# A hybrid GLA and FoX decoder block: other sections first, and the shift's correction in another order

## The chip, the cores and the metric

The kernel runs on one core of one Trainium2 chip. The metric is the device time of one execution in microseconds. The kernel before took 1892.07 us (median of 3 runs, 1889.34 to 1896.68).

## The reference

The block has 256 tokens of width 2048 and one layer. What matters here:

```
mod = silu(c) W_ada + b_ada -> shift1, scale1, gate1, shift2, scale2, gate2
h   = RMSNorm(x) * (1 + scale1) + shift1
proj = h @ w_in          # gq, gk, gv, gg, a_low, fq, fk, fv, f_logit, gate_a, gate_b
branch A: gated linear attention (GLA), 4 heads of 256 keys and 512 values, chunks of 64
branch B: forgetting attention (FoX), 16 heads of 128, softmax with cumulative log-forget bias
x += gate1 * ((sigmoid(gate_a) * (o_A W_A) + sigmoid(gate_b) * (o_B W_B)) W_out)
x += gate2 * (relu(h2 W_1)^2 W_2),  h2 = RMSNorm(x) * (1 + scale2) + shift2
out = RMSNorm(x)
```

All is float32. Since h is a sum, `h @ W = (RMSNorm(x) * (1 + scale1)) @ W + shift1 @ W`; the second product is one row that is the same for all tokens.

## The kernel before

**Weights in units.** Every product with a weight matrix is cut into sections of 512 columns, and each section into 8 units of 256 rows (2 x 128). A unit is 512 KB of float32. There are 608 units, numbered g. For each, SyncE's queue loads `raw` (a ring of 5 buffers), ScalarE copies it to the upper plane `whi` (`hi(g)`, line 701) and VectorE computes the rest `wlo` (`lo(g)`, line 1156), both in rings of 4. TensorE (`token_unit`, line 1734) then does 12 matmuls: 2 token tiles, 2 row blocks, and 3 products (upper x upper, upper x rest, rest x upper) which together keep float32's accuracy. `hi(g)` waits until TensorE has finished unit g - 4. In program order ScalarE and VectorE convert unit g + 3 when they come to the work of unit g (`LEAD = 3`). A load into a raw buffer waits until the stream entry 5 places before it has been used, and the queue is in order.

**Sections.** The order is written out in lists at the top: HEAD (three sections, units 0 to 23), FOX (12 sections, units 24 to 119, in four loops `it` of 24 units), GLA (9 sections, 120 to 191), MIX (gates and branch projections, 192 to 319), OUT (320 to 351), FF (352 to 607). A qk section is 256 columns of gq beside 256 of gk; one unit is two DMAs with 1 KB runs. All other units are one DMA with 2 KB runs. Section n of the attention is transposed after its last unit (`turn`), and the small products of heads, decays and scores stand between units at fixed places.

**The head.** While the first 64 pieces of w_ada (`first`, 512 KB each; scale1 and shift1) stream in, the head's units are computed on activations in which the shift is still missing. `LOAD_AT` says after which piece the loads of units 0 to 26 are issued. `P_LAST` are the last pieces of the four groups; after each, 8 small matmuls (line 1702) turn the accumulated row into columns. The later groups give the shift, which ScalarE (`shift_hi`, line 688) and VectorE (`shift_lo`, 1147) add to hT, 16 row blocks; units from 24 on use the shifted hT. Line 592 loads the `small` columns of w_in in short runs.

**Rides.** What else must be loaded travels between the units: `RIDE_AT[g]` gives the piece that VectorE uses in the work of unit g (`ada`, lines 1244 to 1266), and which is loaded behind unit g + 3. ("a", (m, k)) is piece k of 16 of modulation part m: VectorE accumulates it in `acc`, and at `MOD_AT` TensorE sums over the partitions (lines 1642 and 1644), VectorE takes the result (`mod`). ("w", j) is one of 24 pieces that give the missing row shift1 @ W of the three head sections: 16 pieces with a row block of gv and gg together (`accv`), 8 pieces of qk with two row blocks (`accq`, line 1217, again in 1 KB runs). At `SHIFT_AT` (0, 1, 2) TensorE sums them (`shift_sum`), VectorE adds the row to gv, to gg, or the columns to gq and gk (`shift_add`), and s_wadd counts that. ScalarE's silu of gg (`shift_silu`) follows. `ride_all()` plans all this: every third unit from unit 25, from unit 48 on every second unit until the w pieces are through, then two units and three in turn. Its last modulation rides are on units 317 to 347; a fixed group follows at 360 to 390.

**Order around the change.** After the head ScalarE does `shift_hi` of blocks 8 to 15 and then `hi(27)`. In the first FOX loop come the small forget and decay products (units 35 to 44), and `decay_evac` at unit 45 empties `bT` out of the banks, one of which all sums use. In `fox_scores(0)` (unit 48) the queries, keys and the log sums meet. The second norm (lines 1553 to 1564) stands between OUT and FF; within it the conversions of units 355 to 357 are placed (`NORM2_UNITS`), and only from unit 355 on do the loops of FF convert ahead again; the rides of units 352 to 354 would be used behind the norm.

Of the kernel before, what the change touches and what calls it, by code (L numbers as in the profile page):

```python
# [38 lines left out]
HEAD = [("gg", 0), ("gv", 0), ("qk", 0)]  # L39
FOX = [(what, it) for it in range(4) for what in ("fq", "fk", "fv")]  # L40
# [90 lines left out]
G_SHIFT = G_FOX + 24  # L131
SHIFT_AT = {}
# [25 lines left out]
def ride_all():  # L158

    g, m, k, j, n, free = G_FOX + 1, 0, 0, 0, 0, 0  # L160
    while m < 6:
        if G_SHIFT <= g and j < SHIFTS and (n % 3 < 2 or g < free):
            RIDE_AT[g] = ("w", j)
            j += 1
            if j == KT:
                SHIFT_AT[g + 3], SHIFT_AT[g + 5] = 0, 1
            if j == SHIFTS:
                SHIFT_AT[g + 3] = 2
        elif g >= free:
            RIDE_AT[g] = ("a", (m, k))  # L170
            k += 1
            if k == KT:
                at = g + 3
# [5 lines left out]
        g += 3 if g < G_SHIFT else 2 if j < SHIFTS or n % 2 else 3  # L179
# [48 lines left out]
for _pos, (_kind, _what) in enumerate(STREAM):  # L228
    _loads = 2 if _kind == "g" and UNITS[_what][0][0] == "qk" or _kind == "w" and _what >= KT else 1
    LANDED.append((LANDED[_pos - RING] if _pos >= RING else 0) + 16 * _loads)  # L230

def build(nc, x, c, w_ada, b_ada, g_norm1, w_in, w_gla_a_up, b_gla_a, g_gla_out, b_fox_f,
# [112 lines left out]
    accq = at("accq", [P, NB], gs + 4096)  # L345
# [183 lines left out]
    with nc.Block() as block:  # L529
# [3 lines left out]
        def _(sp):  # L533
# [19 lines left out]
            def load(pos):  # L553
# [16 lines left out]
                elif kind == "w" and what < KT:  # L570
                    both = w_in_v[:, what, C_GV:C_GV + 2 * (C_GG - C_GV)].rearrange("p (a n) -> p a n", a=2)
                    sp.dma_start(r[:], both[:, :, 0:NB]).then_inc(s_raw[pos % RING], 16)
                else:
                    parts = source(what if kind == "g" else UNIT[("qk", 0), what - KT])
# [82 lines left out]
        def _(act):  # L657
# [80 lines left out]
            def fox_stage(it, u):  # L738
# [4 lines left out]
                if u == 8:  # L743
                    stage(("fq", it), fqk_tok)
                if u == 11:
                    if it:
                        act.wait_ge(s_qk, 4 * it)
                    take_turned(("fq", it), ((fq, FSC),))
# [5 lines left out]
            def shift_silu(g):  # L754

                if SHIFT_AT.get(g - 1) == 1:
                    act.wait_ge(s_wadd, 2)
# [153 lines left out]
            for kt in range(8, KT):  # L911
                shift_hi(kt)

            for it in range(4):
                for u in range(24):
                    hi(G_FOX + 24 * it + u + LEAD)
                    if it == 0 and u == 5:
                        stage(("qk", 0), qk_tok)
# [6 lines left out]
                    if it == 0 and u == 8:  # L925
                        take_turned(("qk", 0), ((gq[0], GSC), (gk[0], 1.0)))
# [16 lines left out]
            for it in range(1, 4):  # L943
                for u in range(24):
                    hi(G_GLA + 24 * (it - 1) + u + LEAD)
                    if u == 0 and it == 1:
# [122 lines left out]
        def _(dve):  # L1069
# [127 lines left out]
            for kt in range(8, KT):  # L1197
                shift_lo(kt)

            def shift_piece(j, pos):  # L1200
# [3 lines left out]
                if j == 0:  # L1204

                    dve.wait_ge(s_bt, 4)
                if j < KT:
                    rows = [(accv[:], r[:], j, 2)]
                else:
                    rows = [(accq[:], r[:, k, :], KU * (j - KT) + k, 1) for k in range(KU)]  # L1210
# [8 lines left out]
            def shift_add(g):  # L1219
# [5 lines left out]
                if n < 2:  # L1225
# [840 lines left out]
```

## Time and profile before

| | us |
|---|---|
| median of 3 runs | 1892.07 |
| profiled execution | 1887.05 |
| its span | 1885.3 |
| TensorE busy (matmuls) | 1841.0, 98% |
| VectorE busy | 1227.0, 65% |
| ScalarE busy | 848.3, 45% |
| transfers, mean | 234 GB/s |

Matmuls are pipelined, so a busy TensorE is not one at its peak: a matmul of 0.39 us starts every 0.23. Idle time of an engine is told with what ended it. The transfer share is the mean busy share of 16 DMA engines. The granted clock is in shares of 2.4 GHz.

### The profile page before, as it was taken

What the parts mean: (1) busy time and instruction counts of PE and PEld (TensorE: products, weight loads), DVE (VectorE), ACT (ScalarE), POOL (GpSimd) and SP (SyncE); (2) the same over time, 40 slices, a digit from 0 to 9 for tenths busy, and PEclk for the clock granted to TensorE, in tenths of its full rate; (3) what the DMA queues carried; (4) which work ended last, traced back from release to release, by engine and by line L of the source; (5) the groups of instructions that cost most, each with busy time, mean ns of one, the idle gap of its engine ahead of it and who ended that gap; (6) DMA issues with size and microseconds to landing.
All of it is one profiled execution on the core that took longest, in us unless ns stands there. A gap on an engine that the chain in (4) does not pass through costs nothing.

```text
span 1885.3 us, 21717 instructions
## 1 busy us (share of the span) xinstructions
PE 1841.0 (98%) x8369; PEld 1487.4 (79%) x8369; DVE 1227.0 (65%) x1369; ACT 848.3 (45%) x1075; POOL 17.3 (1%) x40
## 2 busy tenths in 40 slices
PE   6999999999999999999999998999999999999998
PEld 2667888888877888888888886888888888888886
DVE  5886666677666677667666777775555555555555
ACT  4345555454544445334334455443344444444443
POOL 1000000000000000000000000000000000000000
PEclk9999999999999999999999999999999999999999
DMA  9997698899996997899899884886666666666663
GB/s 382 361 330 236 188 227 268 237 219 269 207 222 207 239 259 237 243 258 309 272 253 277 268 295 144 268 276 205 194 186 188 189 196 184 188 193 190 189 189 124
DMA packets 216943, 441.50 MB, mean 234 GB/s; under 512 B 18565, under 2 KB 39141, under 8 KB 216458
## 3 DMA queue, kind: packets, MB, share of 16 engines
q1 hardware_dynamic: 215448, 436.57, 77.8%
q10 hardware_dynamic: 1138, 3.50, 0.5%
q8 instruction: 67, 1.10, 0.2%
q14 instruction: 34, 0.28, 0.0%
q0 software_dynamic: 256, 0.05, 0.0%
HBM read 437.92 MB, written 2.10 MB: 233 GB/s over the span
## 4 chain that ended last, share of the span: by engine, by line
PE 83%; DMA 8%; DVE 5%; issue 2%; ACT 1%; SPq 1%; POOL 0%; ACTq 0%; DVEq 0%; POOLq 0%
PE ps L1734 77%; DMA first<-in_w_ada 4%; DMA raw<-in_w_in 3%; PE ps L1718 1%; DVE wlo L1156 1%; DVE acch L1128 1%; ACT whi L701 1%; PE ps L1837 1%; DVE acc L1266 1%; DMA raw<-in_w_ada 0%; PE ps L1642 0%; PE ps L1644 0%; PE ps L1834 0%; PE ps L1889 0%; DVE xT L1560 0%
## 5 line engine op out<-in xcount | busy, mean ns | idle before, releaser
L1156 DVE TENSOR_TENSOR wlo<-raw,whi 128x1024 fp32r<-128x1024 f32 x604 | 738.6, 1224 | 584.0 <-ACT whi L701 581.6
L701 ACT ACTIVATE whi<-raw 128x1024 fp32r<-128x1024 f32 x604 | 639.2, 1060 | 949.0 <-PE ps L1734 703.6
L1734 PE MATMUL ps<-whi,hT 128*128 128x512 f32 x2304 | 739.2, 396 | 4.1 <-DVE wlo L1156 4.1
L1734 PEld LDWEIGHTS ps<-whi,hT 128*128 128x128 f32 x2304 | 435.2, 189 | 110.4 <-issue 12.1
L1734 PE MATMUL ps<-wlo,hT 128*128 128x512 f32 x1152 | 450.7, 391 | 0.0
L1734 PE MATMUL ps<-whi,obT 128*128 128x512 f32 x1280 | 402.3, 392 | 3.4 <-DVE wlo L1156 2.1
L1734 PE MATMUL ps<-whi,oaT 128*128 128x512 f32 x1248 | 389.0, 390 | 0.0
L1734 PEld LDWEIGHTS ps<-whi,obT 128*128 128x128 f32 x1280 | 241.2, 188 | 54.7 <-DVE wlo L1156 2.8
L1734 PEld LDWEIGHTS ps<-whi,oaT 128*128 128x128 f32 x1248 | 234.3, 188 | 49.0 <-issue 0.5
L1734 PEld LDWEIGHTS ps<-wlo,hT 128*128 128x128 f32 x1152 | 217.9, 189 | 44.8 <-issue 1.2
L1734 PE MATMUL ps<-wlo,obT 128*128 128x512 f32 x640 | 249.8, 390 | 0.0
L1734 PE MATMUL ps<-wlo,oaT 128*128 128x512 f32 x624 | 242.8, 389 | 0.0
L1266 DVE SCALAR_TENSOR_TENSOR acc<-raw,cond,acc 128x1024 f32<-128x1024 f32 x120 | 153.4, 1278 | 0.3
L1734 PEld LDWEIGHTS ps<-wlo,obT 128*128 128x128 f32 x640 | 120.6, 188 | 25.2 <-issue 0.7
L1734 PEld LDWEIGHTS ps<-wlo,oaT 128*128 128x128 f32 x624 | 117.2, 188 | 24.6 <-issue 0.5
L1128 DVE SCALAR_TENSOR_TENSOR acch<-first,cond,acch 128x512 f32<-128x512 f32 (+1 forms) x60 | 59.4, 990 | 15.8 <-DMA first<-in_w_ada 10.0
L1692 PE MATMUL ps<-first,cond 128*1 128x512 f32 x66 | 35.5, 651 | 7.7 <-DMA first<-in_w_ada 7.7
L1525 DVE TENSOR_TENSOR rt<-ps,gate 128x512 f32<-128x512 f32 x40 | 27.4, 685 | 9.5 <-PE ps L1734 9.5
L1529 DVE TENSOR_TENSOR xl<-xl,rt 128x512 f32<-128x512 f32 x40 | 27.7, 692 | 4.5 <-DVE rt L1525 0.5
L1692 PEld LDWEIGHTS ps<-first,cond 128*1 128x1 f32 x66 | 4.0, 85 | 24.5 <-issue 14.7
L1573 DVE TENSOR_TENSOR t<-t 128x512 f32<-128x512 f32 x32 | 20.6, 684 | 0.0
L1579 DVE TENSOR_TENSOR oaT<-ps,oaT 128x512 fp32r<-128x512 f32 x32 | 20.5, 683 | 0.0
(236 smaller groups left out, 801.1 us busy)
## 6 DMA issues: line engine op xcount, KB each, us to landing
raw<-in_w_ff SPq DMA_DIRECT2D x256, 512.0 KB, 4.2
raw<-in_w_in SPq DMA_DIRECT2D x240, 512.0 KB, 6.4
raw<-in_w_ada SPq DMA_DIRECT2D x128, 512.0 KB, 5.4
first<-in_w_ada SPq DMA_DIRECT2D x64, 512.0 KB, 13.0
raw<-in_w_in SPq DMA_DIRECT2D x80, 256.0 KB, 6.4
raw<-in_w_proj_fox SPq DMA_DIRECT2D x32, 512.0 KB, 5.9
raw<-in_w_proj_gla SPq DMA_DIRECT2D x32, 512.0 KB, 5.5
raw<-in_w_out SPq DMA_DIRECT2D x32, 512.0 KB, 5.5
```

Of the source, the lines that this page charges most:

```text
L701: nc.scalar.activation(parts(g)[0][:], raw[POS_G[g] % RING][:], ACT.Copy).then_inc(s_hi, 1)
L1128: V.scalar_tensor_tensor(b[:, c], a[:, c], cond[:, k:k + 1], bih[:] if k == 0 else b[:, c], ALU.mult, ALU.add).then_inc(s_ada, 2)
L1156: V.tensor_tensor(rest[:], raw[POS_G[g] % RING][:], top[:].bitcast(F32), ALU.subtract).then_inc(s_lo, 1)
L1266: V.scalar_tensor_tensor(acc[:], raw[pos % RING][:].rearrange("p k n -> p (k n)"), cond[:, k:k + 1], acc[:], ALU.mult, ALU.add).then_inc(s ...
L1525: V.tensor_tensor(rt[:, t, :], ps[bank(name, t)][:], gate[:, cols], ALU.mult).then_inc(s_bk[bank(name, t)], 1)
L1529: V.tensor_tensor(xl[:, t, cols], xl[:, t, cols], rt[:, t, :], ALU.add).then_inc(s_x2, 1)
L1573: V.tensor_tensor(t5[:, t, :], t5[:, t, :], t5[:, t, :], ALU.mult).then_inc(s_act, 1)
L1579: V.tensor_tensor(oaT[:, 4 * b:4 * b + 4, 1, t * P:t * P + P], ps[bank(("up", n), t)][:].rearrange("p (k n) -> p k n", k=4), oaT[:, 4 * b: ...
L1692: T.matmul(ps[6][0:1, :], cond[:, k:k + 1], first[p % FRING][:, 0:NB], start=(p == p0), stop=(p == p1)).then_inc(s_adp, 1)
L1718: i = T.transpose(ps[bank(name, t)][:, k * P:k * P + P], src[:, t, k * P:k * P + P], ident[:])
L1734: i = T.matmul(ps[bank(name, t)][:], src[:, kt, hl, tk], w[:, k, :], start=(kt == 0 and n == 0), stop=(kt == KT - 1 and n == 2))
L1837: i = T.matmul(ps[4][:, c0:c0 + keys], fq[:, j, b * P:b * P + P], fk[:, j, 0:keys], start=False, stop=True, skip_group_check=True)
```

## The change

The head's third section becomes ("fq", 0), and ("qk", 0) takes its place as the first section of FOX, computed with the shifted activations. The corrections follow: now fq is corrected (8 pieces, first in order, one DMA each), and gv and gg after it. The pieces of fq ride on units 25 to 42, its sum stands at unit 46, in front of `fox_scores(0)`; gv and gg are summed at 113 and 115. The modulation pieces begin at unit 28, with one ride on five units up to 43, then on every second unit up to 119, on every third up to 191, and then two and three in turn, up to unit 318; the next group is at 324 to 354. Every sum stands 4 units behind its last piece instead of 3. `hi(27)` and `lo(27)` stand behind block 11 of the shift instead of behind block 15.

```diff
-HEAD = [("gg", 0), ("gv", 0), ("qk", 0)]
-FOX = [(what, it) for it in range(4) for what in ("fq", "fk", "fv")]
+HEAD = [("gg", 0), ("gv", 0), ("fq", 0)]
+FOX = [("qk", 0), ("fk", 0), ("fv", 0)] + [(what, it) for it in range(1, 4) for what in ("fq", "fk", "fv")]
...
-G_SHIFT = G_FOX + 24
-SHIFT_AT = {}
+SHIFT_Q = (25, 27, 30, 32, 35, 37, 40, 42)
+SHIFT_AT = {46: 0}
...
-    g, m, k, j, n, free = G_FOX + 1, 0, 0, 0, 0, 0
+    for j, g in enumerate(SHIFT_Q):
+        RIDE_AT[g] = ("w", j)
+    g, m, k, j, n, free = 28, 0, 0, UG, 0, 0
     while m < 6:
-        if G_SHIFT <= g and j < SHIFTS and (n % 3 < 2 or g < free):
+        if g >= G_FOX + 24 and j < SHIFTS and (n % 2 == 0 or g < free):
             RIDE_AT[g] = ("w", j)
             j += 1
-            if j == KT:
-                SHIFT_AT[g + 3], SHIFT_AT[g + 5] = 0, 1
             if j == SHIFTS:
-                SHIFT_AT[g + 3] = 2
+                SHIFT_AT[g + 4], SHIFT_AT[g + 6] = 1, 2
         elif g >= free:
             RIDE_AT[g] = ("a", (m, k))
             k += 1
             if k == KT:
-                at = g + 3
+                at = g + 4
...
-        g += 3 if g < G_SHIFT else 2 if j < SHIFTS or n % 2 else 3
+        g += 5 if g < 43 else 2 if g < G_GLA else 3 if g < G_MIX or n % 2 else 2
...
-    accq = at("accq", [P, NB], gs + 4096)
+    accq = at("accq", [P, NB], rm + 12288)
...
             for kt in range(8, KT):
                 shift_hi(kt)
+                if kt == 11:
+                    hi(G_FOX + LEAD)
...
-                if n < 2:
+                if n == 0:
+                    dve.wait_ge(s_bt, 4)
+                    V.tensor_scalar(wcol[:], ps[7][:, 0:4], FSC, None, ALU.mult).then_inc(s_wcol, 1)
+                    dve.wait_ge(s_wcol, 1)
...
+                    for j in range(4):
+                        i = V.tensor_scalar(fq[:, j, :], fq[:, j, :], wcol[:, j:j + 1], None, ALU.add)
                     i.then_inc(s_wadd, 1)
                     return
...
+                name, dst = ((("gv", 0), gv[0]), (("gg", 0), gg[0]))[n - 1]
...
                 if n == 0:
+                    pe.wait_ge(s_wadd, 1)
                     pe.wait_ge(s_rowcum, 128)
```

The waits on s_wadd follow the new order (`gla_values` 2 instead of 1, the silu 3 instead of 2; `gla_decayed` no longer has one).

## Rows read from the trace of the kernel before

**Rows 1.** the page's part 4, the chain that ended last, by engine.

```profile
PE 83%; DMA 8%; DVE 5%; issue 2%; ACT 1%; SPq 1%; POOL 0%; ACTq 0%; DVEq 0%; POOLq 0%
```

**Rows 2.** waits of TensorE: us in total, times, longest.

```profile
PE ps L1692 <- DMA first<-in_w_ada: 7.7, 4, 3.3
...
PE ps L1642 <- DVE acc L1266: 3.5, 1, 3.5
```

**Rows 3.** table of stretches: us, PE, PEld, DVE, ACT, POOL busy, clock, transfer share, GB/s.

```profile
58.00:77.00 19.00, 17.96 (x80) 12.58 (x78) 13.91 (x15) 4.29 (x6) 0.00 (x0) 1.00 1.01 326
77.00:108.00 31.00, 30.70 (x112) 19.93 (x112) 29.32 (x33) 15.93 (x27) 0.00 (x0) 0.94 1.04 396
150.00:165.00 15.00, 15.00 (x64) 12.32 (x64) 11.37 (x12) 7.06 (x8) 0.00 (x0) 0.89 0.93 299
504.00:560.00 56.00, 55.38 (x273) 44.42 (x271) 37.85 (x46) 25.89 (x34) 1.69 (x1) 1.00 0.98 224
560.00:575.00 15.00, 11.13 (x43) 9.09 (x44) 10.82 (x16) 5.95 (x9) 0.00 (x0) 0.77 0.77 248
```

**Rows 4.** timeline of TensorE and its weight loads: start, us, instruction, idle before.

```profile
77.30 1.02 PE L1692 MATMUL ps<-first,cond 128*1 128x512 f32 x2 [1.34 <-DMA first<-in_w_ada]
...
127.76 1.02 PE L1692 MATMUL ps<-first,cond 128*1 128x512 f32 x2 [2.88 <-DMA first<-in_w_ada]
...
149.81 0.50 PE L1734 MATMUL ps<-whi,hT 128*128 128x512 f32 x1 [2.99 <-DVE wlo L1156]
...
560.34 0.19 PEld L1734 LDWEIGHTS ps<-whi,hT 128*128 128x128 f32 x1 [1.38 <-DVE wlo L1156]
...
566.91 1.36 PEld L1642 LDWEIGHTS ps<-ones,acc 128*128 128x128 f32 x6 [3.96 <-DVE acc L1266]
```

**Rows 5.** chain in order of time, 500 to 582 us: start, us, what.

```profile
501.87 5.51 PE ps L1734 x24
...
507.45 1.07 ACT whi L701
...
547.94 8.91 DMA raw<-in_w_in
...
565.58 1.29 DVE acc L1266
...
566.91 3.57 PE ps L1642 x16
...
570.48 4.37 PE ps L1734 x12
...
574.86 1.94 PE ps L1889 x40
```

**Rows 6.** timeline of ScalarE in the head and around unit 46.

```profile
100.75 1.06 ACT L701 ACTIVATE whi<-raw 128x1024 fp32r<-128x1024 f32 x1 [2.05 <-DMA raw<-in_w_in]
...
104.65 1.06 ACT L701 ACTIVATE whi<-raw 128x1024 fp32r<-128x1024 f32 x1 [2.05 <-DMA raw<-in_w_in]
...
119.17 1.06 ACT L701 ACTIVATE whi<-raw 128x1024 fp32r<-128x1024 f32 x1 [2.09 <-DMA raw<-in_w_in]
...
125.20 1.06 ACT L701 ACTIVATE whi<-raw 128x1024 fp32r<-128x1024 f32 x1 [4.17 <-DMA raw<-in_w_in]
...
144.25 1.31 ACT L688 ACTIVATE hT<-xT,modc 128x256 fp32r<-128x256 f32 x3 [6.35 <-DVE modc L1135]
...
147.46 1.98 ACT L701 ACTIVATE whi<-raw 128x1024 fp32r<-128x1024 f32 x2
...
219.27 2.04 ACT L810 ACTIVATE bT<-ps 128x512 f32<-128x512 f32 x4
```

**Rows 7.** group of VectorE's accumulations of one 512-column row.

```profile
L1217 DVE SCALAR_TENSOR_TENSOR accq<-raw,modc,accq 128x512 f32<-128x512 f32 x15 | 11.2, 749 | 0.3
```

**Rows 8.** timeline of VectorE after the second norm; the page's part 6.

```profile
1176.68 4.63 DVE L1156 TENSOR_TENSOR wlo<-raw,whi 128x1024 fp32r<-128x1024 f32 x4 [0.47 <-ACT whi L701]
...
raw<-in_w_ff SPq DMA_DIRECT2D x256, 512.0 KB, 4.2
```

More of the change, by code:

```diff
@@ L228 @@
 for _pos, (_kind, _what) in enumerate(STREAM):
-    _loads = 2 if _kind == "g" and UNITS[_what][0][0] == "qk" or _kind == "w" and _what >= KT else 1
+    _loads = 2 if _kind == "g" and UNITS[_what][0][0] == "qk" else 1
     LANDED.append((LANDED[_pos - RING] if _pos >= RING else 0) + 16 * _loads)
@@ L569, in load @@
                                  ).then_inc(s_raw[pos % RING], 16)
-                elif kind == "w" and what < KT:
-                    both = w_in_v[:, what, C_GV:C_GV + 2 * (C_GG - C_GV)].rearrange("p (a n) -> p a n", a=2)
+                elif kind == "w" and what >= UG:
+                    both = w_in_v[:, what - UG, C_GV:C_GV + 2 * (C_GG - C_GV)].rearrange("p (a n) -> p a n", a=2)
                     sp.dma_start(r[:], both[:, :, 0:NB]).then_inc(s_raw[pos % RING], 16)
                 else:
-                    parts = source(what if kind == "g" else UNIT[("qk", 0), what - KT])
+                    parts = source(what if kind == "g" else UNIT[("fq", 0), what])
                     n = NB // len(parts)
@@ L747, in fox_stage @@
                         act.wait_ge(s_qk, 4 * it)
-                    take_turned(("fq", it), ((fq, FSC),))
+                        take_turned(("fq", it), ((fq, FSC),))
+                    else:
+                        take_turned(("qk", 0), ((gq[0], GSC), (gk[0], 1.0)))
                 if u == 16:
@@ L754, in shift_silu @@
             def shift_silu(g):
-                if SHIFT_AT.get(g - 1) == 1:
-                    act.wait_ge(s_wadd, 2)
+                if SHIFT_AT.get(g - 1) == 2:
+                    act.wait_ge(s_wadd, 3)
                     nc.scalar.activation(gg[0][:], gg[0][:], ACT.Silu).then_inc(s_silu, 1)
@@ L1198, in _ @@
                 shift_lo(kt)
+                if kt == 11:
+                    lo(G_FOX + LEAD)
             def shift_piece(j, pos):
@@ L1203, in shift_piece @@
                 dve.wait_ge(s_raw[pos % RING], landed(pos))
-                if j == 0:
+                if j == UG:
                     dve.wait_ge(s_bt, 4)
-                if j < KT:
-                    rows = [(accv[:], r[:], j, 2)]
+                if j < UG:
+                    rows = [(accq[:], r[:, k, :], KU * j + k, 1) for k in range(KU)]
                 else:
-                    rows = [(accq[:], r[:, k, :], KU * (j - KT) + k, 1) for k in range(KU)]
+                    rows = [(accv[:], r[:], j - UG, 2)]
                 for n, (acc_, w, kt, inc) in enumerate(rows):
@@ L1450, in _ @@
                     g = G_FOX + 24 * it + u
-                    lo(g + LEAD)
+                    if it or u:
+                        lo(g + LEAD)
                     mod(g)
@@ L1657, in shift_sum @@
                     pe.wait_ge(s_wadd, shifts)
-                if n < 2:
-                    i = T.matmul(ps[7][:], ones[:], accv[:, n, :], start=True, stop=True)
+                if n:
+                    i = T.matmul(ps[7][:], ones[:], accv[:, n - 1, :], start=True, stop=True)
                 else:
@@ L1936, in _ @@
                     if it == 0 and u == 7:
-                        turn(("qk", 0), qk_tok)
+                        turn(("fq", 0), fqk_tok)
                     if u == 10:
-                        turn(("fq", it), fqk_tok)
+                        turn(("fq", it) if it else ("qk", 0), fqk_tok)
                     if u == 18:
```

33 lines of the change are left out of this document (13 added, 20 removed).

## The prediction

> **What bounds the kernel now.** I read the profile in this order: shares and the chain that ended last, the waits of TensorE, tables of stretches, and the chain and timelines of the stretches where it stood.
> The chain is TensorE for 83%, transfers for 8%, VectorE for 5% [rows 1]. A weight unit is 12 matmuls; 24 of them take 5.51 us [rows 5], so a unit costs 2.73 us at full clock and 608 units 1660 us. What can be won lies where TensorE waits or runs at the lower of its two clock levels. Its waits by name are few: 7.7 us for `first` pieces, 3.5 us for one modulation sum [rows 2].
> Two places hold them. *The head* (until 150 us): the transfers are full (share 1.04, 396 GB/s between 77 and 108 us [rows 3]) and TensorE stands 1.34 us at 76, 2.88 us at 124.9 for a `first` piece and 2.99 us before unit 27 [rows 4]. *The first loop of GLA*: between 504 and 560 us transfers arrive at 224 GB/s with a share of 0.98 [rows 3] and land 8.9 us after the issue [rows 5]; the planes get late, and at last the weight loads stand 1.38 us before unit 151 and 3.96 us before the sum of unit 152 [rows 4]. Then the clock is at its 1.2 GHz level for a while (0.77 over 560 to 575 us [rows 3]); 12 matmuls take 4.37 us instead of 2.73 and the sum's 16 take 3.57 [rows 5].
> All durations are of one execution of 1887.05 us (span 1885.3, 1.75 around it). The median of the runs is 1892.07; I take the difference found off that median.
>
> **The change part by part.**
> *1. Section qk leaves the head, fq enters.* A qk unit is two DMAs in 1 KB runs, an fq unit one in 2 KB runs. Price of the short runs: in the transfer-full head ScalarE's copies come every 3.90 us (100.75 to 104.65) for two `first` pieces and a unit; the two copies around a qk unit (119.17 to 125.20) are 6.03 us apart [rows 6], 2.1 us more. The stretch of 58 to 77 us, where the other qk units are loaded, has 326 GB/s against 396 [rows 3]: 19 x 326 = 6.19 MB would have needed 15.6 us, so 3.4 us are lost over three to four units, about 1.0 each. I take 1.1 per unit, the cheaper and broader of the two (an isolated interval contains other lateness). The head has 8 qk units before and 3 after (units 24 to 26 are loaded before the last pieces): 5 x 1.1 = 5.5 us of transfers less. TensorE has no other room there: between its gaps it is filled by units and its row products of `first`. So the gain is at most the gaps, 1.34 + 2.88 = 4.2, plus the clock lost in 77 to 108 us (0.94 [rows 3]: 31 x 0.06 = 1.9). I take 4.5 us; bounds 0 (VectorE becomes the limit at once: it is busy 29.3 of 31 us there [rows 3]) and 6.1.
> *2. Unit 27's conversion goes ahead of four shift copies.* The eight copies run from 144.25 to 147.46, 0.4 us each, and the conversion stands behind them [rows 6]. Four fewer are 1.6 us off the 2.99 us gap [rows 4]. Bounds 0 (the transfer is not there yet) and 3.0. I take 1.6. VectorE's order moves alike; unit 30 is the first to need the copies that are now behind.
> *3. Rides.* I counted the ride units of both plans. Units 24 to 47 carry 13 rides where they had 8; 48 to 119 one on every second unit in both; 120 to 191 every third unit (24) where there were five in twelve (30); after that five in twelve in both, 6 units later, so that the last modulation rides sit on units 348 to 354 instead of up to 347.
> *3a. The first loop of GLA.* From the conversion of unit 137 to that of 151, 14 units and 6 rides came in 49.4 us (507.45 to 547.94 + 8.91 in the chain [rows 5]), 2.47 us a transfer. After the change three rides lie there: 17 x 2.47 = 42.0 us. TensorE needs 38.2 us for 14 units and about 5 for GLA's head work (scores 1.94 [rows 5], a turn 0.9, values some 2), 43. So the planes keep pace even if the transfers stay as slow, and the three units of lead (8.2 us) are not used up. What goes is 1.38 + 3.96 idle, 1.9 in the sum (3.57 against 1.7) and 1.6 in unit 152: 8.8 us. Nothing is late next: the sum now stands four units behind its last piece, and the planes of a unit are issued by VectorE behind that piece. I take 8.5; bounds 3 (the idle time of the sum alone, when lateness returns at another unit) and 8.8.
> *3b. The first loop of FOX.* Five more rides, and qk's short runs on units 24 to 31. A ride of a modulation costs VectorE 1.28 us [rows 5], one of fq two rows of 0.75 [rows 7]; VectorE is busy 11.4 of 15 us in the tightest stretch, 150 to 165 [rows 3], so one ride more fits. Later in this loop TensorE has small products beside the units, which gives transfers room; only units 28 to 34 are tight. There seven units and five rides come while TensorE needs 20 us (7 x 2.73 and a turn of 0.9), and at 1.32 us a transfer (524 KB at 396 GB/s) they take 15.8, plus 4 x 1.1 for the short runs: 20.2. That is level, with no plane in hand. I take 0.5; bounds 0 and 22 (rival C).
> *3c. The sum at unit 46* waits for the evacuation of `bT`, which ends at 219.27 + 2.04 = 221.31 [rows 6]. It follows a conversion of 1 us that the end of unit 44 released, so TensorE ends unit 45 at 218.3 + 2.73 = 221.0 and stands some 0.5 us with the hand-over; bounds 0 and 3. The corrections themselves are as many as before: three sums, with the additions on VectorE beside TensorE. The first attention scores wait for this correction two units later: 5.4 us, while it needs about 2.
> *3d. The start of the feed-forward part.* Rides of units 352 and 354 are issued by VectorE only after its norm loop, at 1176.2 us. Two things stand behind them: the four conversions `lo` that began at 1176.68 [rows 8], first 2 x 1.28 later; and in the ring of five buffers the loads of units 359 and, on the same queue, 360 to 362, which until now had landed long before. Load 359 goes out at 1177.5, lands 4.2 us later [rows 8], and ScalarE and VectorE need 2.3 for it: 1184.0, against 1181.1 when TensorE wants it. With the pieces' sum ahead of unit 358 late as well, all within this, the lateness at unit 359 is 2.9 less what the median hides in a shorter landing. I take 2.0; bounds 0 and 4.
> *4. Sums a unit on.* Only one sum waited (3.5 us [rows 2], counted in 3a): 0 beyond that. Eight short-run pieces less among the rides of 99 to 119, 8 x 1.1 us of transfers: TensorE does not wait there, 0. The silu of gg moves from unit 101 to 116, with its table load; ScalarE has room in both, 0. If that cover were gone it would cost 2.3.
> Sum: 4.5 + 1.6 + 8.5 - 0.5 - 0.5 - 2.0 = 11.6. That makes 1875.4 of the profiled execution, and 1892.07 - 11.6 = 1880.5 of the median.
>
> *A rule against part 1.* The Trainium skill, "DMA: Bandwidth & Descriptors", Specifications, gives 512 B as the smallest transfer for line rate. By it 1 KB runs cost nothing extra, the 5.5 us of transfers would not exist, and the sum would be 7.1 instead of 11.6 (rival A). The trace speaks against it with 326 against 396 GB/s [rows 3].
>
> **Rivals.**
> *A. The head gains nothing from the shorter transfers.* For: TensorE and VectorE are themselves nearly full there (30.7 and 29.3 of 31 us [rows 3]). Against: both stand for `first` pieces exactly after the qk loads [rows 4]. 1880.5 + 4.5 = 1885.
> *B. The stall of the GLA loop only moves.* The bytes are the same, and five more rides come early; slow transfers (full share at little over 200 GB/s) occur in FOX too. Then 3a gives 0.5: 1888.5. Against: FOX's units cost TensorE 3.2 us with its attention work, and no wait of TensorE falls there [rows 2].
> *C. Slower: the first loop of FOX starves.* Place: units 28 to 34, entered without any plane in hand. If the transfers there have the price of the slow stretch (524 KB at 224 GB/s = 2.34 us [rows 3]), 12 transfers take 28.1 + 4.4 = 32.5 us, TensorE's work 20: 12.5 us of standing, and the clock at its lower level over 20 us costs 10 more: 1880.5 + 22.5 = 1903. It decides from about 1.8 us a transfer on; below that the lateness is under 6 us. Against: before, this stretch ran at 299 GB/s with a share of 0.93 [rows 3], so it was not at the transfers' limit.
> *D. More is won.* Head 6.1, unit 27 3.0 with the clock kept up over 150 to 165 (0.89 [rows 3], 1.6), 3a 8.8, nothing for 3b to 3d: 19.5 less, 1872.5.
>
> **Chances.** Forecast 0.50 (own range 1876 to 1886), A 0.17, B 0.13, C 0.10, D 0.10. A measurement of this kernel tells about 0.5% (9.5 us) from no change, so faster means under 1882.6: three quarters of the forecast's share and D, 0.48. Slower means over 1901.5: C, 0.09. Within: 0.43. The range 1872 to 1893 leaves out C and the ends of D.
>
> **What would show it.** 1: no wait of TensorE for `first` at 76 and 125 us, and the last head sum 4 us earlier. 2: the gap before unit 27 at 1.4. 3a: no idle TensorE and full clock between units 137 and 153. 3b: waits on `lo` between 145 and 165 us. 3d: a wait of TensorE on `lo` at unit 358 or 359, loads of w_ff issued only after the norm loop. The forecast is wrong if the head's end does not move or if waits on `lo` of more than 5 us in all stand elsewhere.

## The result and the profile after

The changed kernel takes 1886.86 us (median of 14 runs, 1882.35 to 1890.21), the kernel before in the same comparisons 1890.95 (14 runs, 1888.71 to 1896.68). The ratio is 0.9974 (95% interval 0.9965 to 0.9984): 4 to 5 us faster, where 11.6 were forecast. The profiled execution took 1890.05 us, with a span of 1888.3; that single execution is 3.0 us longer than the one of before, though the medians stand the other way. So the same kernel was run again (e1, 5 runs): 1883.63 us, 7.9 less than the 1891.52 of the kernel before beside it, ratio 0.9959 (0.9947 to 0.9971), span 1881.1. Both profiles are read below. Ratios leave out runs in a slower state; there was one, a run of e3 with 4786.47 us.

The chain by engine and the waits of TensorE after the change (us in total, times, longest), against [rows 1, 2]:

```profile
PE 90%; DMA 3%; DVE 3%; SPq 1%; issue 1%; ACT 1%; POOL 0%; POOLq 0%; DVEq 0%; ACTq 0%
```

```profile
PE ps L1741 <- DVE wlo L1162: 8.0, 8, 2.2
...
PE ps L1725 <- ACT fqk_tok L724: 4.0, 1, 4.0
PE ps L1699 <- DMA first<-in_w_ada: 3.9, 2, 3.3
...
PE ps L1651 <- DVE acc L1273: 1.0, 1, 1.0
...
PE ps L1669 <- issue: 0.5, 1, 0.5
```

The kernel before had this line for the lower planes:

```profile
PE ps L1734 <- DVE wlo L1156: 6.2, 4, 3.0
```

The wait for `first` has halved and the 3.5 us wait for a modulation sum is gone. The lower planes are waited for eight times now in place of four, 8.0 us in all in place of 6.2. New is the 4.0 us wait for `fqk_tok`, the copy of the head's fq section out of the banks; ScalarE makes it behind the conversion of unit 32, which is late. The table of stretches, against [rows 3] (us, busy of PE, PEld, DVE, ACT, POOL, clock, transfer share, GB/s):

```profile
58.00:77.00 19.00, 19.00 (x84) 13.10 (x82) 13.28 (x15) 4.24 (x4) 0.00 (x0) 1.00 1.04 401
77.00:108.00 31.00, 29.56 (x115) 18.93 (x113) 29.09 (x33) 16.12 (x28) 0.00 (x0) 1.00 1.03 383
150.00:165.00 15.00, 8.55 (x37) 6.40 (x35) 8.60 (x10) 6.15 (x7) 0.00 (x0) 0.90 0.92 262
186.00:205.00 19.00, 19.00 (x62) 12.90 (x61) 10.54 (x14) 12.70 (x14) 0.00 (x0) 0.82 0.46 141
504.00:560.00 56.00, 56.00 (x288) 45.75 (x287) 36.34 (x49) 26.09 (x36) 1.15 (x1) 1.00 0.94 192
560.00:575.00 15.00, 15.00 (x76) 12.27 (x75) 12.36 (x17) 9.59 (x12) 0.00 (x0) 1.00 0.77 261
```

Both places that were to be won show it: 401 GB/s at 58 to 77 us and full clock in the head, and no idle time and full clock in 504 to 575. But between 150 and 165 us TensorE is busy 8.55 of 15 us, where it was busy all of them. The timeline of TensorE in the changed kernel shows what it waits for (start, us; idle before and its cause in brackets):

```profile
89.63 0.50 PE L1741 MATMUL ps<-whi,hT 128*128 128x512 f32 x1 [1.31 <-DVE wlo L1162]
...
144.51 0.50 PE L1741 MATMUL ps<-whi,hT 128*128 128x512 f32 x1 [1.39 <-DVE wlo L1162]
...
153.05 0.50 PE L1741 MATMUL ps<-whi,hT 128*128 128x512 f32 x1 [2.23 <-DVE wlo L1162]
...
163.30 1.97 PE L1725 MATMUL ps<-ident,fqk_tok 128*128 128x128 f32 x8 [3.95 <-ACT fqk_tok L724]
...
1174.55 0.50 PE L1741 MATMUL ps<-whi,obT 128*128 128x512 f32 x1 [1.36 <-DVE wlo L1162]
...
1178.62 1.12 PE L1651 MATMUL ps<-acc,ones 128*128 128x512 f32 x2 [1.01 <-DVE acc L1273]
...
1183.67 0.50 PE L1741 MATMUL ps<-whi,obT 128*128 128x512 f32 x1 [0.87 <-DVE wlo L1162]
```

To see where time comes and goes I took the start of the same matmuls in each trace and their difference to before (us, minus is earlier):

| kernel | last head sum (142.1) | turn behind unit 31 (162.4) | turn of fk (205.3) | first FOX scores (226.3) | GLA scores, loop 1 (518.2) | loop 2 (574.8) | end of OUT (1152.0) | first turn in FF (1193.1) |
|---|---|---|---|---|---|---|---|---|
| changed | -3.7 | +0.9 | +6.8 | +8.5 | +7.8 | -0.5 | -0.3 | +3.0 |
| e1, changed again | -3.9 | -0.7 | +1.1 | +2.8 | +2.1 | -6.3 | -6.8 | -4.2 |
| e12, before again | +2.6 | +2.6 | +5.8 | +5.8 | +5.8 | +6.9 | +7.6 | +7.6 |

Of the head's gain only 0.4 to 0.6 us is there at the head sum before the last (at 107.97 us before, 107.56 and 107.41 now): the wait at 76 us is gone, but the 1.31 us at 89.63, for a lower plane, are new. The other 3.3 us come behind it, where the kernel before stood 2.88 us for `first`.

Between 162 and 205 us two executions of one kernel differ by 3 to 4 us. The stretch of 186 to 205 us has the granted clock at 0.82 in the changed kernel's profile above and in that of e12, so part of it at the 1.2 GHz level. In e1 190 to 200 us has 1.00, and from the turn at 172.53 us to that of fk nothing is lost. Elsewhere the traces of one kernel agree within 3 us, so I judge each step within its own stretch.

The account of e1: head -3.9; +4.9 from there to 205 us; +1.7 in the stretch with the sum at unit 46, of which 0.7 comes back by 518 us; -8.3 in GLA's first loop; -0.5 until the end of OUT; +2.6 at the start of FF; together -4.2, the difference of the spans. The 4.9 are large against the forecast, as part 2 gave 1.6 in them: 6.5 us are lost by something else. Some 1.7 of them come after the standing itself, by the clock: from the turn behind unit 31 to the next one e1 takes 10.8 us, the kernel before 9.1, and over 160 to 170 us e1 has the clock at 0.83:

```profile
160.00:170.00 10.00, 8.25 (x33) 7.03 (x34) 8.07 (x9) 6.71 (x10) 0.00 (x0) 0.83 0.82 276
```

From the last head sum to the turn behind unit 31, e1 takes 23.5 us, the first profile of the changed kernel 24.9, and e5, which has the same work there, 25.2; the kernel before took 20.3 (e12 20.4, and e14, its equal there, 18.8). The loss is in every execution, its size within some 2 us. The experiments therefore ask above all what these are.

### The profile page after: what moved, and what is told of

Its sections match the earlier page's. It is cut to its first block, busy times and chain, and to the rows that moved or that the text cites. A ratio compares the mean times of both kernels' runs of the same rounds, so it can differ in the third digit from the quotient of the medians.

```text
span 1888.3 us, 21707 instructions
## 1 busy us (share of the span) xinstructions
PE 1844.3 (98%) x8369; PEld 1487.0 (79%) x8369; DVE 1226.0 (65%) x1368; ACT 848.0 (45%) x1075; POOL 17.7 (1%) x40
## 4 chain that ended last, share of the span: by engine, by line
PE 90%; DMA 3%; DVE 3%; SPq 1%; issue 1%; ACT 1%; POOL 0%; POOLq 0%; DVEq 0%; ACTq 0%
PE ps L1741 83%; DMA raw<-in_w_in 2%; PE ps L1725 1%; DMA first<-in_w_ada 1%; DVE wlo L1162 1%; PE ps L1845 1%; DVE acch L1134 1%; PE ps L1699 1%; SPq L577 0%; ACT whi L701 0%; SPq L592 0%; PE ps L1897 0%; PE ps L1709 0%; PE ps L1649 0%; PE ps L1651 0%
## 5 line engine op out<-in xcount | busy, mean ns | idle before, releaser
L1741 PEld LDWEIGHTS ps<-wlo,oaT 128*128 128x128 f32 x624 | 117.2, 188 | 24.5 <-issue 0.5
```

Of the source, the lines that this page charges most:

```text
L1741: i = T.matmul(ps[bank(name, t)][:], src[:, kt, hl, tk], w[:, k, :], start=(kt == 0 and n == 0), stop=(kt == KT - 1 and n == 2))
```

## The experiments

All edits are made on the changed kernel, unless said otherwise. Differences are to before, at the matmuls of the table above.

**e1, the changed kernel again.** No edit.

> The changed kernel once more. It tells how much of the profiled loss in the first FOX loop (13.8 us from the start of unit 27 to the first attention scores) is there in every execution. Theory (the loads behind unit 27 starve, always): the last head sum near 138.4 us, three or more waits of TensorE on lo between 144 and 160 us, the first scores near 234 us; 0.997 of the kernel before. Rival (chance: the low clock between 190 and 205 us, 4.8 us of it, came once): the scores at 229 to 231 us.

Measured: 1883.63 us (0.9959) and the row above. The losses before 162 us and at FF stayed, the one at 186 to 205 us went: it isn't the change's.

**e2, long runs.** Units 24 to 31 in one transfer of 512 neighbouring columns; the keys of GLA's first head are then wrong.

```diff
...
+        if (what, it) == ("qk", 0):
+            return [w_in_v[:, ks, C_GQ:C_GQ + NB]]
```

> Changed: units 24 to 31 read 512 columns that lie together (one DMA, 2 KB runs) in place of 256 of gq and 256 of gk, so the attention of GLA's first head gets other keys. Theory S (the short runs in the tight stretch are the cost): the waits between 144 and 164 us vanish, 10 to 12 us less than the changed kernel, 0.991 of before. Rival L (the load of the small columns holds SyncE's queue): 4.4 us of transfers fewer at most, the conversions of 28 and 29 hardly earlier, 2 to 5 us less. Rival R (the five more rides): 2 to 5 us less as well.

Measured: 1877.7 us, 0.9927 (0.9915 to 0.9939). The turn behind unit 31 at -5.7, the first scores at -3.9, where e1 has -0.7 and +2.8. The two transfers of these units are worth 5 to 6.6 us.

**e4, rides later.** The 14 rides of units 25 to 47 on units 31 to 47.

```diff
-SHIFT_Q = (25, 27, 30, 32, 35, 37, 40, 42)
+SHIFT_Q = (31, 33, 34, 36, 37, 39, 40, 42)
+FIRST_A = (32, 35, 38, 41, 44, 47)
...
```

> Changed: the 14 rides up to unit 47 lie on units 31 to 47 instead of 25 to 47, so none is loaded among the units 28 to 33; all else from unit 49 on is as in the changed kernel. Theory R (the denser rides are the cost): the waits between 144 and 164 us vanish, 8 to 12 us less than the changed kernel. Theories S and L: four transfers of 1.3 to 2 us fewer ahead of unit 32: 3 to 6 us less, and the wait for unit 28 at the head's end (1.3 to 2.6 us) stays.

Measured: 1878.82 us, 0.9932 (0.992 to 0.9945); turn at -6.3, scores at -3.3. With the split transfers but without the rides between them the loss is gone too: 18.0 us from the last head sum to the turn, 18.2 in e2. So the loss takes both; the two edits together weren't run. ScalarE's conversions show the arrival of the units. In e1, units 29 to 31 (`hi` of a unit starts when its transfer has landed):

```profile
149.30 1.06 ACT L701 ACTIVATE whi<-raw 128x1024 fp32r<-128x1024 f32 x1 [3.70 <-DMA raw<-in_w_in]
152.69 1.06 ACT L701 ACTIVATE whi<-raw 128x1024 fp32r<-128x1024 f32 x1 [2.32 <-DMA raw<-in_w_in]
157.55 1.06 ACT L701 ACTIVATE whi<-raw 128x1024 fp32r<-128x1024 f32 x1 [3.80 <-DMA raw<-in_w_in]
```

and in e4, without rides between them, units 29 to 31 and the first of fk:

```profile
146.99 1.06 ACT L704 ACTIVATE whi<-raw 128x1024 fp32r<-128x1024 f32 x1 [1.54 <-DMA raw<-in_w_in]
150.39 1.06 ACT L704 ACTIVATE whi<-raw 128x1024 fp32r<-128x1024 f32 x1 [2.34 <-DMA raw<-in_w_in]
153.25 1.06 ACT L704 ACTIVATE whi<-raw 128x1024 fp32r<-128x1024 f32 x1 [1.79 <-DMA raw<-in_w_in]
154.53 1.06 ACT L704 ACTIVATE whi<-raw 128x1024 fp32r<-128x1024 f32 x1 [0.23 <-DMA raw<-in_w_in]
```

A split unit comes 2.9 to 3.4 us behind the one before it, the first unit of fk behind the last of them 1.3 us. The forecast had 2.4 (1.32 + 1.1) for a split unit.

**e3, without the small columns.** The `small` transfers left out; forget and decay logits are then wrong.

```diff
...
-                    sp.dma_start(small[:, :, 0:RANK], w_in_v[:, :, C_LOW:C_LOW + RANK]).then_inc(s_small, 16)
-                    sp.dma_start(small[:, :, 32:32 + FH], w_in_v[:, :, C_FL:C_FL + FH]).then_inc(s_small, 16)
...
```

> Left out: the two loads of the small columns (forget-gate logits and the low-rank part are then zero). Theory L (SyncE's queue spends 8 to 11 us on their 4096 short runs, and the transfer engines run dry at 130 to 137 us): the loads of units 28 to 31 go out 8 to 10 us earlier, no wait of TensorE after unit 27, 10 to 13 us less than the changed kernel, 0.991 of before. Theory S (short runs of qk): 3 to 6 us less. Rival R (rides): 3 to 6 us less.

Measured: 1882.7 us (median of all six runs), 0.995 (0.9937 to 0.9962); turn at -4.0, so without the small columns TensorE is through with unit 31 3.3 us earlier than in e1. At the first scores the profile is back at +2.5, with a clock of 0.82 over 186 to 205 us. The chain of e1 (start, us, what) shows how:

```profile
127.28 8.37 SPq L592
135.70 1.98 SPq L577
137.72 0.47 SPq L577
138.23 0.47 SPq L577
138.75 0.47 SPq L577
139.26 10.03 DMA raw<-in_w_in
149.30 1.07 ACT whi L701
150.40 1.24 DVE wlo L1162
151.65 8.48 DMA raw<-in_w_in
```

One issue of `small` occupies SyncE's queue for 8.37 us, and the load of unit 28 is queued behind it; the two loads of the chain then land 10.0 and 8.5 us behind their issue. The kernel before had this issue too, in the same place, so it isn't the cause alone; but it takes the lead that could have covered the slow units, and the prediction did not count it.

**e7, unit 27 back.** Part 2 undone: `hi` and `lo` of unit 27 behind block 15 again.

> Part 2 undone: unit 27 is converted behind block 15 of the shift again. By the prediction's term TensorE starts unit 27 1.6 us later (gap 3.0 instead of 1.4). Theory (the transfers of units 28 to 31 decide what follows): the first attention scores come at the same time as in e1 within 0.5 us, so the 1.6 us were lost again and the total is unchanged. Rival (the term adds): 1.6 us more than the changed kernel.

Measured: 1886.82 us, 0.9978 (0.9968 to 0.9988). The weight loads stand 3.43 us before unit 27 against 1.82 in e1 (the matmuls 3.01 against 1.40), so part 2 takes its 1.6 us off this gap. Whether the kernel keeps them is not shown. The turn behind unit 31 is at +1.8 against -0.7 in e1, but 1.1 of that was there at the last head sum; from there to the turn e7 takes 24.9 us, which lies between the 23.5 and 25.2 of the executions with part 2. The medians of e7 and of the changed kernel, 1886.82 and 1886.86, don't differ either.

**e5, FF's rides earlier; e9, both e4 and e5.** The rides of the last modulation piece on 324 to 328 (every unit) and then every second unit to 350, all ahead of the norm.

```diff
-_g = ride(6, _g, 2, G_FF + 6)
+for _k in range(KT):
+    RIDE_AT[_g + (_k if _k < 5 else 2 * _k - 4)] = ("a", (6, _k))
+_g = sums_at(6, G_FF + 6)
```

> The changed kernel with the last modulation pieces packed one unit apart at 324 to 328, so that the last one is on unit 350 instead of 354. Theory (pieces held through the second norm keep raw buffers and VectorE's turn): TensorE no longer waits at units 358 and 359, and the first transpose of the feed-forward part comes 2.6 us earlier against the second norm than in e1; 2.6 us less than the changed kernel in all. Rival (the norm itself got later, or the load on unit 350 delays it): the delay of 2.6 us stays, or moves ahead of the norm.

> e4 and e5 together: no ride among units 28 to 33 and none held through the second norm. Theory: the two losses are apart and add: 6 us and 2.6 us less than the changed kernel, some 1875 us or 0.992 of before, with a span near 1873.5. Rival (what is saved early is lost later to transfers): not faster than e4.

Measured: e5 1883.55 us, 0.9962 (0.995 to 0.9974); e9 1878.93, 0.994 (0.9928 to 0.9952). From the end of OUT to the first turn in FF these two lose 0.0 us; the changed kernel loses 3.2, e1 2.6, e4 3.4. So the loss hangs on the rides that are used behind the norm. But the packed rides cost 1.8 to 2.3 us in OUT: from 1035 to 1095 us e5 goes from -4.9 to -2.6, e9 from -10.3 to -8.5. Little or nothing is left of the gain: e9 is level with e4, and e5 with e1.

**e13, rides spread.** e4, and on units 144 to 167 (GLA's second loop; the expectation counts from the loop in FOX and says third) rides two and three units apart, so that the last lies on 350 without any packed ones.

```diff
...
-        g += 5 if g < 43 else 2 if g < G_GLA else 3 if g < G_MIX or n % 2 else 2
+        g += 2 if g < G_GLA else 3 if g < 144 or 168 <= g < G_MIX or n % 2 else 2
```

> The changed kernel with no modulation piece before unit 31 and the pieces of GLA's third iteration at every second or third unit in turn, so that the last one of FF's modulation rides on unit 350 and not on 354, without pieces on adjacent units. Theory: the first FOX iteration is as in the run with the rides later (transpose of unit 31 near 156 us), FF's start loses none of its 2.6 to 3.4 us, MIX and OUT pay nothing back; the stall in GLA's third iteration, if any, costs less: 1875 to 1877. Rival: the denser rides in GLA's third iteration starve TensorE there, and the time is 1878 to 1882.

Measured: 1878.86 us, 0.9935 (0.992 to 0.995), no loss at FF and none in OUT, but 1.3 us between 575 and 1035 us (-8.6 to -7.3) that e4 doesn't have. It is level with e4: the rides have to go somewhere, and three places charge 1.3 to 3.4 us for them.

**e8, the head's fq in two transfers of neighbouring halves; e11, of halves 1024 columns apart.** Now the first step: is it the run length that makes the head's old transfers slow? In e11 the queries are wrong.

```diff
...
+                    if kind == "g" and UNITS[what][0] == ("fq", 0):
+                        parts = [parts[0][:, :, 0:HK], parts[0][:, :, HK:NB]]
```

```diff
...
+                        parts = [w_in_v[:, ks, c:c + HK] for c in (C_FQ, C_FQ + C_GK - C_GQ)]
```

> The changed kernel with the fq units of the head loaded as two DMAs of 256 columns, in 1 KB runs as the qk units were. Theory (the run length is what the head gains by): waits of TensorE for first pieces are back and the last head sum comes 3 to 5 us later than in e1, at 141.5 to 143 us; the three short units 24 to 26 are short besides, so it may be up to 5. Rival (1 KB runs are at line rate, something else moved the head): the sum stays at 138.3 us.

> The changed kernel with the head's FOX queries read as two stretches of 256 columns that lie 1024 columns apart, as GLA's queries and keys did there before (the second stretch is not the right one, so the queries are wrong; bytes and counts are those of the head before). Theory A (the distance costs): 58 to 77 us moves about 326 GB/s, and the last sum of the head is at 141.5 to 142.5 us. Theory B (neither distance nor length costs in the head; the kernel before was late there for another reason): about 395 to 401 GB/s and 137.5 to 139 us.

The stretch of 58 to 77 us in e8:

```profile
58.00:77.00 19.00, 19.00 (x83) 12.83 (x82) 13.03 (x15) 4.30 (x7) 0.00 (x0) 1.00 1.04 394
```

in e11:

```profile
58.00:77.00 19.00, 19.00 (x85) 13.46 (x83) 13.45 (x13) 4.24 (x4) 0.00 (x0) 1.00 1.03 335
```

and in the second profile of the kernel before (e12):

```profile
58.00:77.00 19.00, 18.23 (x81) 12.72 (x80) 13.87 (x15) 4.30 (x6) 0.00 (x0) 1.00 1.02 330
```

> The kernel before, unchanged, for a second profile. If its head is slow by its loads, the last sum of the head is again at 142 us and 58 to 77 us moves about 326 GB/s; if that was chance of one execution, they are at 138 to 139 us and about 400 GB/s, and the first step of the prediction has no gain to explain.

e8's last head sum is at -4.7 (1886.35 us, 0.9982, 0.9971 to 0.9992), e11's at +5.7 (one run, 1892.84 us). The same 1 KB runs, the same number of transfers, the same bytes: with the halves from neighbouring columns the stretch moves 394 GB/s, from columns 4 KB apart 335, and the second profile of before (one run, 1894.63 us) repeats the 326 with 330. The split units are about a third of what is loaded in this stretch; the rest are `first` pieces. The Trainium skill, "DMA: Bandwidth & Descriptors", Specifications, puts the smallest transfer for line rate at 512 B; e8's 394 GB/s agree with it, and the reason that the first step gave, the run length, falls.

**e10, the same question for units 24 to 31.** Two transfers as in the changed kernel, but of neighbouring columns (the keys are wrong). The expectation's 512 bytes should be 1 KB: a run is 256 columns of 4 bytes.

```diff
+        if (what, it) == ("qk", 0):
+            return [w_in_v[:, ks, C_GQ + a * HK:C_GQ + a * HK + HK] for a in range(2)]
```

> The changed kernel with the first queries and keys of GLA (units 24 to 31) read from one stretch of w_in of 512 columns, but still as two transfers of 256 columns each. The columns are not the right ones, so the keys of the first GLA iteration are wrong; all instructions and bytes are those of the changed kernel. The run with one transfer of 512 columns reached the transpose behind unit 31 at 156.8 us, the repeated changed kernel at 161.8. Theory A (the distance between the two stretches costs): the transpose is at 156.5 to 158, time 1877 to 1879. Theory B (two transfers with runs of 512 bytes each cost, wherever they lie, in a stretch where the transfers are the bound): 160.5 to 163, time 1882 to 1887.

Measured: 1878.15 us, 0.9936 (0.9919 to 0.9952), turn at -6.0, scores at -4.2: as e2. ScalarE finds units 28 to 30 landed and converts them in one go, and waits for unit 31 alone:

```profile
144.54 2.94 ACT L703 ACTIVATE whi<-raw 128x1024 fp32r<-128x1024 f32 x3
151.41 1.06 ACT L703 ACTIVATE whi<-raw 128x1024 fp32r<-128x1024 f32 x1 [3.93 <-DMA raw<-in_w_in]
```

The stretch of 150 to 160 us in e1 and then in e10, which is further on in its loads there:

```profile
150.00:160.00 10.00, 6.21 (x25) 4.34 (x24) 5.23 (x6) 2.48 (x3) 0.00 (x0) 1.00 0.99 279
```

```profile
150.00:160.00 10.00, 9.08 (x45) 7.29 (x44) 8.44 (x11) 4.04 (x5) 0.00 (x0) 1.00 0.99 321
```

At the same share of 0.99 the transfers move 321 in place of 279 GB/s, and TensorE is busy 9.1 in place of 6.2 of 10 us. What units 24 to 31 lose is the place of the keys, 4 KB from the queries, and nothing in the number or length of the runs. Part of it comes ahead of unit 28: units 24 to 27 are loaded faster too, and the issue of `small` ends at 131.52 us in place of 135.65.

**e16, e17, e18, what about the place.** In the head again: the halves 512 columns (2 KB) apart, 1280 columns (5 KB) apart, and whole 512-column units that come in turn from two regions 4 KB apart. All three read other queries than the kernel needs and were run once each (1893.62, 1886.83 and 1883.15 us), so it is the head that is compared. The edit of e16 against e11 (e17 begins its second half at `C_FQ + C_GK - C_GQ + HK`):

```diff
...
-                        parts = [w_in_v[:, ks, c:c + HK] for c in (C_FQ, C_FQ + C_GK - C_GQ)]
+                        parts = [w_in_v[:, ks, c:c + HK] for c in (C_FQ, C_FQ + NB)]
```

> The changed kernel, the head's FOX queries read as two stretches of 256 columns (1 KB) whose starts lie 512 columns (2 KB) apart, so that 1 KB between them is skipped (wrong columns, same bytes). Adjacent: 394 GB/s at 58 to 77 us and the last sum of the head at 137.4. Starts 4 KB apart: 335 GB/s and 147.8. Theory A (a run of 1 KB with no neighbour read costs): about 335 GB/s and 145 to 149. Theory B (the distance itself): between the two, or as adjacent, 137 to 140.

> As the one before, with the starts 1280 columns (5 KB) apart. Theory A (no neighbour read): again about 335 GB/s and 145 to 149. Theory B1 (a distance of just 4 KB is what costs): 390 to 400 GB/s and 137 to 139. Theory B2 (cost grows with distance): 335 GB/s or less.

> The changed kernel, each unit of the head's FOX queries read in one transfer of 512 columns, but every other unit from 1024 columns further on (wrong columns, same bytes). Theory A (what costs is the 1 KB run with no neighbour read): as the changed kernel, about 400 GB/s and the last sum of the head at 138 us. Theory B (what costs is two regions in turn): about 335 GB/s and 145 to 149.

The stretch in e16, e17 and e18:

```profile
58.00:77.00 19.00, 18.02 (x80) 12.63 (x78) 13.30 (x14) 4.00 (x5) 0.00 (x0) 1.00 1.02 305
```

```profile
58.00:77.00 19.00, 19.00 (x83) 12.82 (x82) 12.97 (x15) 4.29 (x6) 0.00 (x0) 1.00 1.04 394
```

```profile
58.00:77.00 19.00, 19.00 (x83) 12.83 (x82) 13.12 (x14) 4.29 (x6) 0.00 (x0) 1.00 1.04 401
```

2 KB apart is slow (last head sum +3.9), 5 KB apart is as good as neighbouring (-4.5), and turning between regions from unit to unit costs nothing (-4.2). So neither "the neighbour isn't read" nor "further is slower" holds. With 1 and 5 KB fast and 2 and 4 KB slow, the pattern looks like odd against even multiples of 1 KB, but on four distances, and all but 4 KB seen in one profile.

**e19 and e20, can it be mended in a complete kernel?** e19 cuts each query and key unit by rows, so that one transfer reads the queries and the keys of 128 rows. e20 loads the keys of units 24 to 31 from partition 8 on first, and then 0 to 7.

```diff
...
-            return [w_in_v[:, ks, c0 + it * HK:c0 + it * HK + HK] for c0 in (C_GQ, C_GK)]
+            return [w_in_v[:, KU * u + j, C_GQ:C_GV].rearrange("p (a n) -> p a n", a=2)[:, :, it * HK:it * HK + HK]
+                    for j in range(KU)]
...
```

```diff
...
+                            for ps in (slice(8, P), slice(0, 8)):
+                                sp.dma_start(r[ps, :, HK:NB], src[ps]).then_inc(s_raw[pos % RING], 16)
```

> The changed kernel, complete, with each query and key unit of GLA loaded by two transfers that are cut by rows and not by queries and keys: each reads 128 rows, and of each row the 1 KB of queries and the 1 KB of keys that lies 4 KB further on. Theory A (what costs is that two transfers under way at once read at a distance of 4 KB): the reads of one transfer come one behind the other now, and the transpose behind unit 31 comes earlier than the 161.8 us of the changed kernel, at 157 to 159. Rival (a 1 KB run every 4 KB costs in any order, or the two transfers' rows lie an even number of KB apart all the same, as 128 rows of 65664 bytes do): 160 to 164, time as the changed kernel, 1882 to 1886.

> The changed kernel, complete, with the keys of units 24 to 31 loaded from partition 8 to 127 first and then 0 to 7. A row is 65664 bytes, 128 bytes over a multiple of 1 KB, so the key transfer reads 8 rows further on: 1 KB over an even distance, 5 KB in place of 4 from the query transfer beside it. Theory (an even distance in KB costs, an odd one doesn't, as 2 and 4 against 1 and 5 in the head): the transpose behind unit 31 comes at 156 to 158 us, time 1877 to 1879. Rival (the runs do not keep step closely enough for such an offset to matter, or the third transfer costs what it saves): 160 to 163, 1882 to 1886.

Measured: e19 1885.15 us, 0.9971 (0.9959 to 0.9984), turn at -0.5; e20 1889.11, 0.9994 (0.9984 to 1.0004), turn at +2.5. Neither mends it. e19 is the changed kernel's time, so putting both stretches into one transfer doesn't help; its two transfers still read rows 128 x 65664 bytes apart, which is an even number of KB. e20 is worse than e1 by 3.1 us at the turn, but 2.2 of these are there at the last head sum, and from there to the turn it takes 24.5 us, as the changed kernel does. Its shift of 8 rows did not bring what an odd distance brought in the head, and a third transfer per unit came with it, so it doesn't tell the two apart. What in the memory makes even distances slow stays open.

**e14, the kernel before with thinner rides on units 121 to 157 alone.**

```diff
-        g += 3 if g < G_SHIFT else 2 if j < SHIFTS or n % 2 else 3
+        g += 3 if g < G_SHIFT or 121 <= g < 158 else 2 if j < SHIFTS or n % 2 else 3
```

> The kernel before with one part of the change alone: modulation pieces at every third unit instead of every second or third on units 121 to 157, where GLA's first iteration stalled. The last piece of FF's modulation moves to unit 353. Theory: the scores of GLA's second iteration (574.8 us before) come 8 us earlier against the end of the FOX loop, FF's start then loses 2 to 3 us by the later pieces: about 5 to 6 us faster than before, 1885 to 1886. Rival (the stall's gain needs the change's other parts): within 1 us of before at 574.8.

Measured: 1883.82 us, 0.997 (0.9961 to 0.998). From the scores of GLA's first loop to those of its second it gains 10.2 us (+2.1 to -8.1). Some 1.9 of them only move, as the sum that stood at unit 152 stands at 158 now, behind this stretch; the other 8.3 are the whole gain of the changed kernel there. By 1035 us 2.2 are lost again, 1.2 at the last turn of OUT, ahead of which VectorE now has the piece of unit 351 between two additions, and 1.5 at FF's start, where its last piece rides on unit 353. The table of stretches:

```profile
504.00:560.00 56.00, 56.00 (x277) 45.43 (x276) 37.59 (x47) 26.29 (x35) 0.72 (x1) 1.00 0.99 217
560.00:575.00 15.00, 15.00 (x102) 12.50 (x102) 12.09 (x15) 8.86 (x14) 0.00 (x0) 1.00 0.73 233
```

The transfers are as slow as before (217 GB/s at a share of 0.99), but with fewer rides TensorE has no idle time and the full clock. One line of the plan gives as much as the whole change.

## Why the prediction was wrong, step by step

- *Step 3b failed.* It forecast 0.5 us for the transfers of the first loop of FOX; e1 loses 6.5 (4.9, and the 1.6 of part 2), of which some 1.7 by the lower clock behind the standing. Three terms of its sum were mis-sized. A split unit took 2.9 to 3.4 us instead of 2.4, even with no rides between. The stretch did not begin level: the issue of `small` ahead of load 28, 3.3 us of lateness (e3), stood in no term. And with that the pieces that ride there had no cover either (they are six more up to unit 47, 14 in place of 8, where it counted five more). Removing the rides (e4) or the distance (e10, e2) gives 5 to 7 us back. This is rival C's place and mechanism at a quarter to a third of its price: its point of decision, 1.8 us a transfer, was reached by the split units and not by the rest. Its 1903 us did not come.
- *Step 1: its size came out near, its reason fell.* Forecast 4.5, measured 3.7 and 3.9 at the last head sum, no wait for `first` at 76 and 125 us. The first of the two gaps gave next to nothing, as TensorE then stood 1.31 us for a lower plane at 89.63 us: its lower bound (VectorE becomes the limit) held there. Against e12 and e14, whose last head sums are at +2.6 and +2.0, the gain is 5.7 to 6.4. But the price was not of the 1 KB runs (e8) but of the 4 KB between the two stretches (e11). The 326 against 396 GB/s [rows 3] was read rightly as a cost of qk units; that it was the run length was my inference, which no row told from the distance. For step 1 this made no difference, as the whole section moved. It also carried the price of 1.1 us into step 3b, where the units stood in a stretch without cover and cost more.
- *Step 2 held at its place.* The gap before unit 27 is 1.39 us, as forecast, and e7 puts 1.6 us on it; that the kernel as a whole keeps them is not shown.
- *Step 3a held.* Forecast 8.5; measured 8.3 in both profiles, no idle time, clock 1.00. e14 shows that the thinner rides do it alone (8.3). The transfers stayed slow (192 GB/s), which is why counting transfers against TensorE's time was the right sum here. Rival B is excluded in this loop.
- *Step 3c held for its wait.* TensorE stands 0.48 us in front of the sum at unit 46. Up to the first scores the change costs 1.7 us, as the sum itself (0.9 us) is here now; 0.7 come back by 518 us, as the kernel before had its third sum at 464.97 us, at unit 122. Net 1.0 against the forecast of 0.5, within its bounds of 0 to 3.
- *Step 3d held, a little small.* Forecast 2.0, measured 2.6 to 3.4. The waits at 1178.62 and 1183.67 us stand where it put them, at the piece's sum and at unit 359. The one at 1174.55 us is not new; the kernel before stood 2.15 us at its place (1174.81 us).
- *Step 4* cost nothing that a stretch shows.

By size, in e1: 3.9 + 1.6 - 6.5 - 1.7 + 0.7 + 8.3 + 0.5 - 2.6 = 4.2, the difference of the two profiled spans. The medians say 4.1 in the first comparison and 7.9 in that of e1, so the miss against 11.6 is between 3.7 and 7.5 us. The time of 1886.86 lies in the range of 1872 to 1893, near the rivals A and B, but not for their reasons (A's held at the first of the head's two gaps alone, B's not at all): the two wins were real, and other stretches paid more than half of them back.

The best complete kernel here is e4, at 1878.82 us against 1891.52 (0.9932, 0.992 to 0.9945) 12.7 us faster than before: the change with the first loop's rides on unit 31 and later. It keeps the head's and GLA's gain. e9 and e13 are level with it.

## What to carry to other kernels

When a section of loads is moved out of a stretch where the transfers are the limit, price it again where it lands, with what is queued ahead of it on the same queue; an issue of 8 us on that queue takes the lead that would have hidden a slow load. When a stretch of a trace has a low rate, vary length, count and place of the runs one at a time before one of them gets the blame. And spare pieces have no free place in a kernel that is 98% busy: thin them where transfers are slow, and look for the unit from which each neighbouring stretch starts to charge.

## What the hardware showed

In the head from 58 to 77 us, where split units are about a third of the loads, the transfers moved 335 GB/s with the two stretches of a unit 4 KB apart in a row of 65664 bytes (326, 330 and 337 in three profiles with the old head), and 305 with them 2 KB apart; with 1 KB (neighbouring) and 5 KB it was 394, all at a transfer share of 1.01 to 1.04. The Trainium skill, "DMA: Bandwidth & Descriptors", Latency and other measured facts, tells of an effect of place too, on another scale: for copies between HBM tensors with one row per partition it has 207 GB/s at a row pitch of 512 KiB, 164 at 2 MiB and 103 at 4 MiB, where 4 KiB added to the pitch gave 214 again, and it calls the mechanism an inference. No run here has such pitches, and whether the two effects have one cause is not shown.

The second issue of `small` (2048 rows of 64 bytes) held the queue for 8.3 to 10.7 us before, after and in e1, and 6.8 us in e10, where the transfers around it were faster. The first one, with as many rows of the same length, held it for 0.5 to 2.9 us in these four, so the number of rows alone is not the reason, and the reason stays open. And the same program passed 186 to 205 us with the clock at 1.00 or 0.82, worth 3 to 4 us: below such a difference one profile of one execution doesn't decide, which is why the account above goes stretch by stretch.
